# The adaLN shift of a hybrid decoder layer, computed in two halves at two places

### Which function is being tuned?

```
mod = silu(c) @ w_ada + b_ada                    # (B, 3*2048)
shift, scale, gate = split(mod, 3)
h = rms_norm(x, norm_g) * (1 + scale) + shift
z = h @ w_in                                     # 2048 -> 5376
q, k, v, g_attn, u, v_s, g_sgu = split(z)
attn = sliding_window_sink_attention(q, k, v, sinks) * silu(g_attn)
sgu = chunked_spatial_gating(u, v_s, ...) * silu(g_sgu)
x = x + gate * (concat(attn, sgu) @ w_out)
return rms_norm(x, final_g)
```

### What was edited?

The shift's 2,048 channels are taken as two halves of 1,024. The first half's columns are made after group 14 and its corrections' rows (8 of 16 chunks of `q0`, `q1`, `u0`, `u1`, `kv`) after group 15 and K0. The last shift tile is multiplied after the second block of V1, where it was after the third; its columns follow the third block, and the second half's corrections the fourth. VectorE makes the shift vector in two halves, the second one ahead of its eviction of V1. The sums of the shift use bank 6 anew for each half. The modulation rows after it move up by one number.

```diff
@@ ScalarE
             for g in range(U0, GA0):
+                if g == U0 + 6:
+                    mod_row(SHM, SH0 + 2, bank(6))
...
-            mod_row(SHM, SH0 + 4, bank(6))
+            mod_row(SHM + 1, SH0 + 4, bank(6))
             for c in range(2, 16, 3):
                 add_shift(c)
@@ VectorE
+            def shift_half(k):
+
+                e.wait_ge(pe_mt, SHM + k + 1)
+                c = slice(8 * k, 8 * k + 8)
+                stt(modT[:, c].rearrange("p (j m) -> p j m", j=2), bank(6, 0, 8).rearrange("p (m j) -> p j m", j=2), 0.5,
+                    badaT[:, c].rearrange("p (j m) -> p j m", j=2), ALU.mult, ALU.add).then_inc(dve_mod, 1)
+                e.wait_ge(dve_mod, 9 + 2 * k)
+                cp(shc[:, c, 4], modT[:, c]).then_inc(dve_mod, 1)
+
             for g in range(U0, GA0):
+                if g == U0 + 7:
+                    shift_half(0)
...
-                if g == V1:
-                    e.wait_ge(pe_g, done(V1))
-                    ts(V[:, 4:8].rearrange("p a b -> p (a b)"), bank(2 * pr(V1)), 0.5, None, ALU.mult,
-                       ALU.bypass).then_inc(dve_v, 1)
-            e.wait_ge(pe_mt, SHM + 1)
...
+            shift_half(1)
             e.wait_ge(pe_g, done(V1))
+            ts(V[:, 4:8].rearrange("p a b -> p (a b)"), bank(2 * pr(V1)), 0.5, None, ALU.mult,
+               ALU.bypass).then_inc(dve_v, 1)
@@ TensorE
-            def row(name, lhs, b, j=0, first=True, last=True):
+            def row(name, lhs, b, j=0, first=True, last=True, chunks=range(16)):
...
-                for kc in range(16):
+                for kc in chunks:
...
             for g in range(U0, K0):
                 fm(g, "u%d" % ((g - U0) // 4), g % 4)
+                if g == U0 + 6:
+                    cols(SHM, 6, 0, 2).then_inc(pe_mt, 1)
+                if g == U0 + 7:
+                    e.wait_ge(dve_mod, 10)
+                    e.wait_ge(dve_ev, 9)
+                    row("q0", shc, 4, 1, True, False, range(8))
+                    row("q1", shc, 4, 2, False, False, range(8))
+                    row("u0", shc, 4, 3, False, False, range(8))
+                    row("u1", shc, 4, 4, False, False, range(8))
...
             fm(K0, "kv", 0)
+            row("kv", shc, 4, 0, False, False, range(8))
             shift_row(K0)
...
             for b in range(4, 8):
                 m = vblock(b, bank(2 * pr(V1), 128 * (b - 4), 128 * (b - 3)))
+                if b == 5:
+                    shift_tile(3, False, True)
                 if b == 6:
-                    shift_tile(3, False, True)
+                    cols(SHM + 1, 6, 0, 2).then_inc(pe_mt, 1)
             m.then_inc(pe_g, 1)
-            cols(SHM, 6, 0, 4).then_inc(pe_mt, 1)
-            e.wait_ge(dve_mod, 10)
-            e.wait_ge(dve_sp, 36)
-            row("q0", shc, 4, 1, True, False)
-            row("q1", shc, 4, 2, False, False)
-            row("u0", shc, 4, 3, False, False)
-            row("u1", shc, 4, 4, False, False)
-            row("kv", shc, 4, 0, False)
+            e.wait_ge(dve_mod, 12)
+            row("q0", shc, 4, 1, False, False, range(8, 16))
+            row("q1", shc, 4, 2, False, False, range(8, 16))
+            row("u0", shc, 4, 3, False, False, range(8, 16))
+            row("u1", shc, 4, 4, False, False, range(8, 16))
+            row("kv", shc, 4, 0, False, True, range(8, 16))
```

More of the change, by code:

```diff
@@ L29 @@
 SC0, SH0, CO0, GT0 = 0, 4, 8, 13
-SHM, COM, GTM = 4, 5, 6
+SHM, COM, GTM = 4, 6, 7
 SHIFT_AT = {11: 4, 13: 5, 16: 6}
@@ L345, in _ @@
                 e.wait_ge(act_mr, GTM + t + 1)
-                e.dma_start(out=gsum_d[:, sl(t, 512)], in_=modrow[0:128:32, t % 2]).then_inc(d_gr[t % 2], 16)
+                e.dma_start(out=gsum_d[:, sl(t, 512)], in_=modrow[0:128:32, (GTM + t) % 2]).then_inc(d_gr[t % 2], 16)
             e.wait_ge(d_gs, 64)
@@ L531, in mod_row @@
                 if m >= 2:
-                    e.wait_ge(*((pe_mt, m - 1) if m < GTM + 2 else (d_gr[m % 2], 16)))
+                    e.wait_ge(*((pe_mt, m - 1) if m < GTM + 2 else (d_gr[(m - GTM) % 2], 16)))
                 copy(modrow[:, m % 2], src, 0.5 if m >= GTM else 1.0).then_inc(act_mr, 1)
@@ L543, in add_shift @@
             def add_shift(c):
-                e.wait_ge(dve_mod, 9)
+                e.wait_ge(dve_mod, 11)
                 e.wait_ge(pe_g, done(V1))
@@ L946, in shift_tile @@
                     for c in range(2):
-                        r, j = 32 * (kc % 4), 2 * (t // 2) + c
-                        m = mm(bank(6, p=(r, r + 32)), cact[:, 8 * (t % 2) + kc, 4 - j:36 - j], w[:, kc, sl(c, 512)],
+                        r = 32 * (kc % 4)
+                        m = mm(bank(6, p=(r, r + 32)), cact[:, 8 * (t % 2) + kc, 4 - c:36 - c], w[:, kc, sl(c, 512)],
                                first and kc < 4 and c == 0, last and kc >= 4 and c == 1)
                 m.then_inc(pe_ada, 1)
-            def row(name, lhs, b, j=0, first=True, last=True):
+            def row(name, lhs, b, j=0, first=True, last=True, chunks=range(16)):
                 w = qw[:, :, sl(int(name[1]), 512)] if name in ("q0", "q1") else tile(name)
-                for kc in range(16):
+                for kc in chunks:
                     r = 32 * (kc % 4)
@@ L958, in row @@
                            first and kc < 4, last and kc >= 12)
-                m.then_inc(pe_ada, 1)
+                if 15 in chunks:
+                    m.then_inc(pe_ada, 1)
             def cols(m, b, col, n):
@@ L1129, in shift_row @@
                     j = SHIFT_AT[g] - SH0
-                    if j == 0:
-                        e.wait_ge(dve_mod, 7)
-                    shift_tile(j, j == 0, False)
+                    if j % 2 == 0:
+                        e.wait_ge(dve_mod, 7 if j == 0 else 9)
+                    shift_tile(j, j % 2 == 0, j % 2 == 1)
             for g in range(U0, K0):
                 fm(g, "u%d" % ((g - U0) // 4), g % 4)
+                if g == U0 + 6:
[7 more added lines that the diff above has]
+                    row("u1", shc, 4, 4, False, False, range(8))
                 if g == U0 + 3:
```

### What does the profiler show before the change?

The page is one execution under the profiler, slowest core; times in us unless marked ns, Lnnn a source line. Parts: engine busy times, 40 slices in busy tenths (PEclk is TensorE's granted clock), DMA queues, the critical chain, the costliest instruction groups (busy, mean ns, idle before and its releaser), DMA issues.

```text
span 557.0 us, 9073 instructions; the slowest of 8 cores (547.9 to 557.0 us)
## 1 busy us (share of the span) xinstructions
PE 495.6 (89%) x2938; PEld 235.9 (42%) x2938; DVE 279.2 (50%) x525; ACT 186.3 (33%) x536; POOL 130.9 (24%) x151
## 2 busy tenths in 40 slices
PE   0436699999999979999999999999999999999992
PEld 0323344444444465544444444444444444444440
DVE  1333315563102024645655766667668746765543
ACT  1545350121000015065652334355454543122121
POOL 5121600001000022001000110301002635577661
PEclk9957599999999996999999999999999999999998
DMA  8999999999999999999992873099996930653414
GB/s 228 235 265 203 159 160 162 154 192 150 167 161 158 163 130 156 160 160 153 170 151 42 133 110 64 4 150 162 157 180 184 161 143 11 221 222 151 152 77 151
DMA packets 55857, 85.12 MB, mean 153 GB/s; under 512 B 1498, under 2 KB 45682, under 8 KB 52612
## 3 DMA queue, kind: packets, MB, share of 16 engines
q0 software_dynamic: 49840, 55.61, 69.9%
q1 hardware_dynamic: 4788, 28.36, 14.8%
q10 hardware_dynamic: 1184, 0.57, 0.6%
HBM read 131.69 MB, written 8.45 MB: 252 GB/s over the span
## 4 chain that ended last, share of the span: by engine, by line
PE 68%; DMA 14%; DVE 7%; issue 4%; ACT 2%; POOL 2%; ACTq 1%; DVEq 0%; another core or an unknown queue 0%; POOLq 0%; SPq 0%
PE pp L926 66%; DMA vn<-w_ada 6%; DMA qT<-sgu_w 6%; DMA aT<-x 2%; DVE tnha L663 2%; PE pp L1054 1%; ACT atta L614 1%; POOL hTa L505 1%; DVE pp L796 1%; POOL aT L479 1%; DVE hTa L663 1%; ACT tnha L633 1%; DVE sb_nmax L804 1%; DVE mrow L663 1%; ACT cacta L648 0%
## 5 line engine op out<-in xcount | busy, mean ns | idle before, releaser
L926 PE MATMUL pp<-hTa,ring 128*128 128x512 bf16 x768 | 174.0, 384 | 3.2 <-DVE hTa L660 1.8
L926 PE MATMUL pp<-ring,aT 128*128 128x512 bf16 x512 | 113.3, 379 | 2.0 <-DVE mrow L663 1.3
L926 PEld LDWEIGHTS pp<-hTa,ring 128*128 128x128 bf16 x768 | 73.9, 99 | 96.0 <-issue 14.4
L926 PEld LDWEIGHTS pp<-ring,aT 128*128 128x128 bf16 x512 | 49.0, 98 | 61.0 <-issue 4.6
L605 ACT ACTIVATE atta<-atta,sb_rden 128x128 bf16<-128x128 bf16 x128 | 40.9, 390 | 94.1 <-DVE sb_rden L811 94.1
L926 PE MATMUL pp<-ring,hTa 128*128 128x512 bf16 x256 | 57.2, 380 | 0.0
L614 ACT ACTIVATE atta<-pp,sb_nmax 128x129 bf16<-128x129 f32 x128 | 45.4, 369 | 30.7 <-DVE sb_nmax L804 30.7
L505 POOL TENSOR_TENSOR hTa<-hTa 128x512 f32<-128x512 f32 x31 | 50.9, 1660 | 13.9 <-DVE hTa L654 8.1
L648 ACT ACTIVATE cacta<-hTa 128x512 bf16<-128x512 f32 x32 | 20.2, 631 | 63.8 <-POOL hTa L505 61.3
L926 PEld LDWEIGHTS pp<-ring,hTa 128*128 128x128 bf16 x256 | 24.2, 98 | 30.6 <-issue 2.7
L654 DVE TENSOR_TENSOR hTa<-pp,gatea 128x512 f32<-128x512 f32 x32 | 21.6, 685 | 22.9 <-PE pp L926 22.2
(11 more groups left out here) (146 smaller groups left out, 523.0 us busy)
## 6 DMA issues: line engine op xcount, KB each, us to landing
ring<-w_ada POOLq DMA_DIRECT2D x9, 2048.0 KB, 38.0
ring<-w_in POOLq DMA_DIRECT2D x5, 2048.0 KB, 43.1
aT<-x SPq DMA_DIRECT2D x8, 1024.0 KB, 11.5
ring<-w_out POOLq DMA_DIRECT2D x4, 2048.0 KB, 26.3
hTa<-x SPq DMA_DIRECT2D x8, 1024.0 KB, 5.8
y<-hTa SPq DMA_DIRECT2D x7, 1024.0 KB, 4.2
vn<-w_ada POOLq DMA_DIRECT2D x3, 2048.0 KB, 49.0
ring<-w_in POOLq DMA_DIRECT2D x4, 1024.0 KB, 53.9
```

The source lines that it names most:

```text
L926: return e.matmul(out, lhsT=lhs, rhs=rhs, start=start, stop=stop)
```

### How fast was the old version?

| | us |
|---|---|
| time, median of 3 runs (lowest to highest) | 554.93 (553.26 to 557.04) |
| the profiled execution, its own time | 558.58 |
| its span on the slowest core (core 0) | 557.0 |
| spans of the eight cores | 547.9 to 557.0 |
| PE busy in the span | 495.6 (89%) |
| DVE / ACT / POOL busy | 279.2 / 186.3 / 130.9 |
| share of the chain that ended last: PE, DMA, DVE | 68%, 14%, 7% |

### What was expected?

TensorE was taken to bound the stretch, paced by the late last shift tile and the falling clock. Terms would start 4.0 or 2.0 us earlier; taking 3.1 us, 554.9 - 3.1 = 551.8 us, between 548.5 and 555.5 us.

### Did it help?

Change in run time: +0.8%.

| | before | after |
|---|---|---|
| time, median of 13 runs each | 553.95 us | 558.63 us |
| ratio to before, 95% interval | | 1.008 (1.0064 to 1.0096) |
| profiled execution, its own time | 558.58 us | 559.30 us |
| its slowest core | core 0, 557.0 us | core 5, 557.7 us |
| its die medians | 550.9 and 550.5 us | 555.8 and 557.0 us |

The kernel became slower by 0.8%, 4.7 us. The two profiled spans hardly differ, since the execution that was profiled before was 4.6 us above its median, because of one core. The die medians show the loss.

What follows compares the result with a forecast made beforehand.

Steps and rivals of the forecast that it cites:

- The last shift tile lands late: TensorE idles 3.34 us for it: Before the last shift tile: TensorE waits 3.34 us, starting it at 209.26 us; moved work would fill part of this.
- The clock of 0.57 behind the wait: TensorE's granted clock in the 5.3 us after the last shift tile's wait, against 1.00 before; claimed to follow from the idling.
- The change takes away no work: On TensorE: 40 of 80 corrections and half the columns only move ahead of the wait, one values' block behind it.
- half of the columns at 0.5 us: Full-clock price of the shift columns moved ahead of the tile's wait, beside about 2.2 us for the 40 corrections.
- Then the corrections are no longer what comes last: Ahead of the terms: ScalarE's five adds (5.84 us) and row copy (0.60 us) come last; terms start 4.0 or 2.0 us earlier.
- some 2 us: Predicted length of TensorE's new wait for ScalarE ahead of the terms.
- drops the clock a second time: Rival: the wait before the terms halves the clock in the gate groups, costing 5 us, about 557 us; over 1% slower: 0.06.

### Why was the prediction wrong?

**The cause.** The change made the kernel 0.8% slower (553.95 to 558.63 us) because TensorE now waits 2.24 us for ScalarE ahead of the terms' multiplications, and its clock falls behind that wait. The wait is there because half of the corrections, which TensorE used to multiply while ScalarE made its shift adds and copied the terms' row, had been moved ahead of that work. On core 1 the 40 multiplications that follow take 10.48 us in place of 8.80 us. With ScalarE's copy of the terms' row moved ahead of three of its five adds, and all else of the change kept, the wait was gone and the kernel took 554.97 us. With such a wait (2.78 us) put into the old kernel alone, it took 559.51 us, against 554.10 us for the old kernel timed beside it.

**"The last shift tile lands late: TensorE idles 3.34 us for it": the step that failed.** The forecast was 551.8 us (548.5 to 555.5), and its whole gain was taken from this wait, under which the moved corrections were to vanish. It was there on core 0 alone, the slowest core of the profiled execution: that execution took 558.58 us, the median is 553.95 us, and its other seven cores waited 0 to 0.78 us for that tile. Yet the gain read there was taken off a median, 554.9 us. The clock of 0.57 behind the wait was core 0's too; core 1 ran the same stretch at 1.00. On an ordinary core TensorE was busy the whole way, so 40 corrections (2.07 us on core 5 after the change) and half of the columns, moved ahead of the values, pushed the values back by their own length. From the start of the second shift tile (`sh1`) to the terms, those seven cores took 40.97 to 41.81 us before and 43.49 or 43.50 us after. On core 0 the same way did become shorter, from 48.72 to 43.50 us, more than the 2.0 to 4.0 us of the forecast; but one core's gain in one execution is not the kernel's, and whether its tile would have come late again is not known.

**"The change takes away no work": right, but work was added.** The sum put half of the columns at 0.5 us; on core 1 each half took 0.95 or 1.02 us, and the whole in one go 1.03 us, so two goes cost 0.94 us more than one. What the change did take away is the wait of 0.84 us for the shift vector. These two cancel: with the wait for ScalarE removed, `sh1` to the terms takes 41.10 us on core 1, against 40.98 us before.

**"Then the corrections are no longer what comes last": right.** ScalarE is. From the start of its five adds, through the copy, to the terms it is 6.5 to 6.6 us, before (208.41 to 215.00 us on core 1) as after (212.89 to 219.36 us). In the old kernel, 80 corrections and the first chunks of the gate group filled that time, and TensorE came to the terms without a wait. The change took half of the filling out. The wait was foreseen at "some 2 us" and measured 2.24 us; it was booked as part of a gain, because the start of the terms was compared with core 0's late one (223.62 us) rather than with core 1's (215.00 us). Where the corrections were put back behind the values, the wait was 0.29 us and the time 555.62 us, 1.0018 of before.

**The new wait "drops the clock a second time", about 557 us: this way came about.** It had been named as the strongest way to the other side, with a chance of 0.06 for a loss above 1%. Its size was put at 5 us; from the terms to the end of the 40 multiplications, without the wait, core 1 lost 1.8 us and core 5 3.3 us. What was missed is that without core 0's wait there was no gain to set against it.

The Trainium skill's page "TensorE: Matmul & The Clock Gate" says under "What's actually happening" that the array runs throttled by default and is released by its own recent activity. The rows agree as far as they go: on core 5 the clock was 0.50 (1.2 GHz) from 221 to 227 us, behind the 2.24 us wait, and with the wait gone core 1 ran at 1.00 (2.4 GHz) from the corrections to the end of the 40 multiplications.

**Left open.** Why core 0's last shift tile landed late in that one execution was not tried, nor the halved columns by themselves. Shorter waits for that tile stood in other executions too: 0.64 us on one core with the corrections put back, 1.02 and 1.18 us on two cores of the old kernel with the added wait. The small rest of the kernel without the wait, 1.0021 (1.0006 to 1.0037), is larger than the 0.1 us that the rows of core 1 give.

### What carries over to other kernels?

The page shows one core of one execution: before a wait on it is priced as a gain, look whether the other cores have it, and whether that execution's time is the median's. Work on the busy engine that fills the time in which another engine finishes a chain is free where it stands; moved ahead of that chain it delays the chain's start by its length, and the hole it leaves becomes a wait. On TensorE such a wait can cost about twice its length, because the clock falls behind it: here 2.24 us cost core 1 some 4 us, and 2.78 us put into the old kernel cost 5.4 us.

### What did the runs show of the hardware?

Behind a wait of 1.09 or 1.10 us TensorE's clock fell on four cores (40 multiplications in 10.48 us) and stayed up on the four others (8.80 us), in one execution of one program.

VectorE's 11 shift adds took 4.82 us on core 1 before and 6.83 us after the change, where GpSimd issued three weight loads in the same stretch (3.48 us). Three of these adds, one beside each load, took 1.10 to 1.24 us, and the others 0.50 or 0.51 us. Before, it was the other way round: the one load that GpSimd issued during the adds took 2.64 us, where such loads otherwise took about 1.2 us, and the adds 0.52 us each. The Trainium skill's page "SBUF — State Buffer" says under "SBUF: two separate sides" that a VectorE instruction in a two-port mode and a GpSimd instruction exclude each other at a shared pair of ports: the one that starts first has it for the whole instruction, and the other is blocked. Both rows fit that, though no run here tested it or shows in which mode the adds ran. It cost nothing on core 1, where no wait of TensorE in this stretch ended on VectorE's adds. VectorE's and GpSimd's rows on core 1, first of the kernel before, then of the changed kernel:

```profile
208.47 4.82 DVE L660 TENSOR_SCALAR hTa<-hTa,sb_modT 128x1152 bf16<-128x1152 bf16 x11
211.40 2.64 POOL L377 DMA_DIRECT2D ring<-w_ada  x1 [3.49 <-PE pp L926]
```

```profile
213.51 6.83 DVE L662 TENSOR_SCALAR hTa<-hTa,sb_modT 128x1152 bf16<-128x1152 bf16 x11
214.45 1.19 POOL L377 DMA_DIRECT2D ring<-w_ada  x1 [2.63 <-PE pp L933]
215.63 2.29 POOL L377 DMA_DIRECT2D ring<-w_in  x2
```
